# Softmax denominators: a copy on ScalarE and a reciprocal on VectorE in place of a logarithm and an exponential on ScalarE

## The diff under test

ScalarE no longer takes the logarithm of the denominators and the exponential of its negative; it copies the denominators from the PSUM bank into the numerators' partitions, once. VectorE then inverts them in place with its reciprocal instruction, directly ahead of the multiply that uses them. The semaphore of the logarithm now counts the copies, and the one of the inverse is raised by VectorE and waited for by VectorE itself.

```diff
@@ denominators(hp, a), on ScalarE
             e.wait_ge(sem["pv_mm"], NU * hp + a - NP0 + 1)
             if u >= 2:
                 e.wait_ge(sem["onum"], u - 1)
-            e.activation(out=rd[nlo:nlo + 64, :], in_=banks[6 + u % 2][dlo:dlo + 64, :], func=AF.Ln).then_inc(sem["ln_den"], 1)
-            e.wait_ge(sem["ln_den"], u + 1)
-            e.activation(out=rd[nlo:nlo + 64, :], in_=rd[nlo:nlo + 64, :], func=AF.Exp, scale=-1.0).then_inc(sem["rden"], 1)
+            e.activation(out=rd[nlo:nlo + 64, :], in_=banks[6 + u % 2][dlo:dlo + 64, :], func=AF.Copy).then_inc(sem["den"], 1)
@@ gated(hp, a), on VectorE
             cols = slice(r * 512, (r + 1) * 512)
+            e.wait_ge(sem["den"], u + 1)
+            e.reciprocal(out=rd[lo:lo + 64, :], in_=rd[lo:lo + 64, :]).then_inc(sem["rden"], 1)
             e.wait_ge(sem["rden"], u + 1)
             if u >= 2:
                 e.wait_ge(sem["uT"], u - 1)
```

More of the change, by code:

```diff
@@ L33 @@
     "v_ones", "item_mm", "sq", "nrm_mm", "ln_q", "rstd_q", "qk", "vt", "turn_mm", "v",
-    "sz1", "s_mm", "pexp", "pmask", "pv_mm", "ln_den", "rden", "onum", "uT",
+    "sz1", "s_mm", "pexp", "pmask", "pv_mm", "den", "rden", "onum", "uT",
     "end_norm", "end_conv", "end_l0",
```

## What the kernel has to compute

```python
o, lse = dilated_window_group(q, k, v, window, dilation, slopes)   # for each of 3 groups
wts = jax.nn.softmax(jnp.stack(lses), axis=0)
o = jnp.sum(wts[..., None] * jnp.stack(outs), axis=0)
...
return (o * jax.nn.silu(z)) @ w_out
```

## Baseline

| | before |
|---|---|
| median of 3 runs | 1644.09 us (1641.04 to 1646.74) |
| profiled execution: time, span of the slowest core | 1643.72 us, 1642.1 us |
| spans of the 8 cores | 1634.7 to 1642.1 us, granted TensorE clock 0.940 to 0.943 of full |
| busy over the span: TensorE, ScalarE, VectorE, GpSimd | 1377.5, 850.7, 743.8, 275.7 us |
| attention, 1090 to 1190 us: TensorE, ScalarE, VectorE busy | 94.76, 79.87, 62.22 us of 100, TensorE's clock 1.00 |
| one unit, 1163.48 to 1171.33 us (7.85 us): the same | 7.66, 6.29, 5.23 us |
| a unit with heavier scalings, 1124.13 to 1132.04 us (7.91 us): the same | 7.71, 6.29, 6.23 us |

### Profiler output for the unedited kernel

How to read it: one execution, slowest core, us unless ns; L and a number is a source line. 1 busy time by engine, 2 the same in 40 slices (tenths; PEclk the granted TensorE clock), 3 DMA queues, 4 the chain that set the end, 5 groups by cost and what they waited for, 6 DMA issues and landing times.

```text
span 1642.1 us, 28226 instructions; the slowest of 8 cores (1634.7 to 1642.1 us)
## 1 busy us (share of the span) xinstructions
PE 1377.5 (84%) x9472; PEld 748.3 (46%) x9472; DVE 743.8 (45%) x1236; ACT 850.7 (52%) x1401; POOL 275.7 (17%) x443
## 2 busy tenths in 40 slices
PE   0345799999999747768999999999999999999879
PEld 0122344444444213334565655556555565555534
DVE  1030011111111755513575665656656567565843
ACT  3050111111111525565788787777877877788620
POOL 2010633322210554421000000000000000000400
PEclk9656899999999878979999999999999999999979
DMA  9928311001130110004032220322203222020423
GB/s 206 183 25 130 45 20 20 10 11 20 20 49 0 49 54 0 1 1 68 8 47 43 43 40 8 47 43 44 40 7 49 40 44 40 13 45 5 149 96 154
DMA packets 48649, 78.59 MB, mean 48 GB/s; under 512 B 11520, under 2 KB 23552, under 8 KB 48512
## 3 DMA queue, kind: packets, MB, share of 16 engines
q0 software_dynamic: 35696, 43.06, 18.2%
q1 hardware_dynamic: 12816, 33.73, 6.2%
HBM read 107.78 MB, written 12.06 MB: 73 GB/s over the span
## 4 chain that ended last, share of the span: by engine, by line
PE 69%; ACT 10%; DMA 7%; issue 7%; DVE 4%; POOL 2%; ACTq 0%; DVEq 0%; POOLq 0%
PE bank L483 23%; PE bank L400 13%; DMA arena<-ada_w 7%; PE bank L470 5%; PE bank L511 4%; PE bank L560 4%; PE bank L381 3%; PE bank L384 3%; PE bank L450 3%; PE bank L534 3%; PE bank L430 2%; PE bank L529 2%; DVE arena L864 2%; ACT arena L685 1%; ACT arena L580 1%
## 5 line engine op out<-in xcount | busy, mean ns | idle before, releaser
L483 PE MATMUL bank<-hT,arena 128*128 128x512 bf16 x2048 | 506.9, 381 | 0.5 <-ACT hT L602 0.5
L483 PEld LDWEIGHTS bank<-hT,arena 128*128 128x128 bf16 x2048 | 200.1, 100 | 184.2 <-issue 3.6
L400 PE MATMUL bank<-arena 128*128 128x512 bf16 x992 | 218.5, 379 | 14.3 <-DVE arena L832 14.3
L716 ACT ACTIVATE arena<-bank 128x512 bf16<-128x512 f32 (+1 forms) x320 | 179.7, 562 | 30.8 <-PE bank L511 30.5
L685 ACT ACTIVATE arena<-bank,epsb 128x512 f32<-128x512 f32 x192 | 132.1, 688 | 110.4 <-PE bank L450 110.4
L920 DVE SCALAR_TENSOR_TENSOR arena<-bank,gq,arena 128x512 bf16<-128x512 f32 x96 | 84.7, 882 | 161.0 <-ACT arena L688 160.9
L400 PEld LDWEIGHTS bank<-arena 128*128 128x128 bf16 x992 | 95.8, 97 | 134.3 <-issue 18.0
L511 PE MATMUL bank<-arena 128*128 128x256 bf16 (+1 forms) x768 | 118.9, 250 | 22.7 <-ACT arena L716 22.5
L470 PE MATMUL bank<-arena,hT 128*128 128x128 bf16 x2048 | 135.1, 219 | 0.0
L688 ACT ACTIVATE arena<-arena 128x512 f32<-128x512 f32 x192 | 121.1, 631 | 17.9 <-ACT arena L685 0.4
L470 PEld LDWEIGHTS bank<-arena,hT 128*128 128x128 bf16 x2048 | 125.2, 106 | 8.1
(11 more groups left out here) (102 smaller groups left out, 1689.1 us busy)
## 6 DMA issues: line engine op xcount, KB each, us to landing
arena<-w POOLq DMA_DIRECT2D x88, 256.0 KB, 5.1
arena<-ada_w POOLq DMA_DIRECT2D x6, 2048.0 KB, 32.6
xs<-x SPq DMA_DIRECT2D x16, 512.0 KB, 28.1
arena<-wo SPq DMA_DIRECT2D x16, 512.0 KB, 3.5
y<-xs SPq DMA_DIRECT2D x16, 512.0 KB, 2.7
arena<-w POOLq DMA_DIRECT2D x8, 512.0 KB, 6.5
uT_keep<-arena SPq DMA_DIRECT2D x28, 128.0 KB, 1.9
hT<-uT_keep SPq DMA_DIRECT2D x7, 512.0 KB, 8.1
```

Of the source, the lines that this page charges most:

```text
L400: mm = e.matmul(banks[pc][:, :], lhsT=diag[sl][:, k, :], rhs=ub[sl][:, r_, 8 + c_:520 + c_], start=(k == 0), stop=(k == KW - 1))
L483: mm = e.matmul(banks[b][:, :], lhsT=w[:, dc, :], rhs=hT[:, dc, r * 512:(r + 1) * 512], start=(dc == 0), stop=(dc == 7))
L716: e.activation(out=dst, in_=banks[5][:, 0:tot], func=AF.Exp).then_inc(sem["pexp"], 1)
```

## A guess before measuring

It took TensorE as pacing units at 7.85 us before and VectorE after: a mean of 5.5 us, a 3.4 us reciprocal and some 0.3 us of waits, about 9.2 us; 64 units add 83 us, so 1727; predicted 1725 us, range 1665 to 1785.

## Timing with the edit

Change in run time: +5.0%.

The changed kernel takes 1725.87 us (median of 8 runs, 1724.87 to 1729.03); its time is 1.0504 times that of the kernel before, 95% interval 1.049 to 1.0518. That is some 82 us more. (Of every kernel here the disturbed runs, in which the cores of one die run at a lower clock, are left out.)

The account below looks back on a forecast made before the run.

Parts of the forecast that it names:

- The length of the reciprocal, from the one of 4 elements: VectorE, attention stage: 178 ns for 4 elements gives 5 to 7.5 ns an element, 2.7 to 4.0 us for 512.
- the rival with about 1637 us: VectorE: 178 ns are fixed cost, 512 elements take about 0.7 us and fit into idle time; chance of faster 0.07.
- VectorE becomes the limit wherever units run: Attention units: with 3.4 us added VectorE needs 8.6 us in light periods, 9.6 in heavy ones, against 7.85.
- It is the amount of work, not its place: Mask-first run's theory: VectorE's work limits units, 8.6 to 9.0 us with projections; 1715 to 1728 us in all.
- The saving on ScalarE is worth almost nothing: ScalarE, 64 units: dropping the 0.63 us exponential saves 40 us, none on the path that sets the end.
- 64 units at 1.3 us each, 83 us: Attention stage: each unit takes about 9.2 us, 1.3 us more; times 64 this is 83 us, so 1727 us.
- the mean of 5.5 us: VectorE's assumed mean work in a unit without the reciprocal, across light and heavy periods; some 0.3 us of waits added.

## Afterwards

### Why the prediction was right

The prediction was 1725 us, and the time is 1725.87 us. The main cause of the outcome is the one it named: VectorE's reciprocal takes 3.34 us for 512 columns, 64 times, and with it VectorE has more to do in a unit than TensorE. (A unit is one head and 512 of its tokens, whose values are divided by their denominators. Each of the eight pairs of heads has eight units, and beside the units of all pairs but the last one TensorE also runs projections of the next pair.) With the reciprocal alone taken out the kernel takes 1638.37 us, 0.33% less than before the change; so the 214.0 us of reciprocals cost some 87 us, and the rest of the change gives back about 5.

- *The length of the reciprocal, from the one of 4 elements.* Estimated at 2.7 to 4.0 us, reckoned with 3.4; measured 3.34 us. Working back from 178 ns at 4 elements, with the fixed part of small operations beside it, was enough to tell it from the 0.7 us that other operations of 512 columns take, on which the rival with about 1637 us rested. The Trainium skill ("VectorE: DVE Perf Modes", "First, the fixed hardware budget") describes it as an iterative divide with a repeat count of 8, and the trace agrees in direction, with 3.34 us where a multiply of the same shape took 0.69. With the clock of 0.96 GHz that the Trainium skill gives for VectorE ("VectorE: DVE Perf Modes", "Specifications"), and the repeat count read as eight cycles for each element, an estimate is 4.3 us for 512; the 3.34 us measured are less, and the measurement decides.
- *VectorE becomes the limit wherever units run.* Right for the seven pairs with projections, not for the last. Between two reciprocals in a pair from the middle VectorE is busy for 8.41 of 8.82 us, where it was 5.23 of 7.85; the sum forecast 5.2 + 3.4 = 8.6 us of work and some 0.3 us of waits that stay, and 0.34 us at the two dependent multiplies stayed. TensorE's waits for a mask, the multiply on VectorE that must come ahead of TensorE's values, grew from 2.4 to 63.9 us.
- *It is the amount of work, not its place.* Shown for the pairs with projections. With the mask put ahead of the reciprocal the kernel took 1721.85 and 1725.38 us: the wait moved to another mask and the unit stayed at 8.70 us. With the reciprocal cut to 256 columns (1.745 us) it took 1654.22 us, and a middle pair took 54.8 us, no more than the 54.9 of the kernel before. So beside projections VectorE's idle time took the first half of the reciprocal for nothing, and the second half cost all of the 7.5 us that a middle pair lost: a threshold, as work against TensorE's pace has it.
- *The saving on ScalarE is worth almost nothing.* Right within a small term: about 5 us of the 40 us that ScalarE no longer works.
- *64 units at 1.3 us each, 83 us.* The total was right, its parts were not. In the pairs with projections a unit lost 7.5 / 7 = 1.07 us, some 60 us for 56 units in place of 73; the heavier scalings, which the mean of 5.5 us (between 5.2 and 6.2) takes for three units in ten, come in one of the seven periods. The last pair was not singled out, and its eight units lost 21.2 us in place of about 10. There no projections of a next pair run beside the units, so the reciprocal stands in a chain that was short before: in the last five periods a unit took 4.2 to 5.0 us and now takes 7.4 to 7.8. One round of this chain in the changed kernel, and behind it the same four matmuls in the kernel before:

```profile
1634.62 3.35 DVE L962 RECIPROCAL arena<-arena 64x512 f32<-64x512 f32 x1 [1.33 <-ACT arena L725]
1638.13 0.68 DVE L966 TENSOR_TENSOR arena<-bank,arena 64x512 f32<-64x512 f32 x1 [0.17 <-DVE arena L962]
...
1639.60 0.41 DVE L945 TENSOR_TENSOR arena<-arena 128x512 bf16<-128x512 bf16 x1
...
1640.16 1.01 PE L534 MATMUL bank<-arena 128*128 128x128 bf16 x4 [3.21 <-DVE arena L945]
...
1641.32 0.59 ACT L725 ACTIVATE arena<-bank 64x512 f32<-64x512 f32 x1 [3.73 <-PE bank L534]
...
1642.01 3.35 DVE L962 RECIPROCAL arena<-arena 64x512 f32<-64x512 f32 x1 [1.33 <-ACT arena L725]
```

```profile
1566.80 0.60 PE L534 MATMUL bank<-arena 128*128 128x128 bf16 x4
```

VectorE is not full here: from the fourth unit on it idles for 1.33 us or more ahead of each reciprocal until the copy of the next denominators (L725) is there. The copy waits for the values (L534), the values for their mask (L945), and the mask stands behind the reciprocal. Here, unlike beside projections, its place counts: with the mask ahead of the reciprocal the last pair took 50.1 us in place of 60.7, with VectorE busy for 46.94 of 50.00 us. A smaller part is TensorE's granted clock, 0.65 of full over the last pair where it was 0.83: the four matmuls took 1.01 us where they took 0.60, which as an estimate from these two rows is some 0.4 us of the 3.0 us that a unit lost. With the logarithm and the exponential put back for the last pair alone the kernel took 1703.31 and 1704.53 us, about 22 us less. That the two errors cancelled is chance.

### What to carry to other kernels

An operation may go to an engine that looks idle only as far as its idle time in one period of the pipeline reaches: here 7.85 - 5.23 = 2.62 us stood against 3.34 us, and beside projections half of the operation fitted in for nothing. Where the engine has no time left, another order of its work does not help (a unit of 8.70 us with the mask ahead of the reciprocal); where it has time left, it does (the last pair, 60.7 to 50.1 us). The operation's length has to be read from a row of its own kind, since a reciprocal of 512 columns took nearly five times as long as a multiply of the same shape (3344 against 689 ns). The advice of the Trainium skill ("ScalarE: Activation LUTs", "What it computes") to use VectorE for reciprocals is about ScalarE's own Reciprocal function; here a logarithm and an exponential on ScalarE, 1.22 us together, were the cheaper way. The end of a pipeline, where the work that hid an engine's load has run out, is to be priced apart.

### What the runs showed of the hardware

VectorE's reciprocal, f32 on 64 partitions, took 3344 ns for 512 columns and 1745 ns for 256. By these two it goes by its columns at (3344 - 1745) / 256 = 6.25 ns each, with a fixed part of 1745 - 256 x 6.25 = 145 ns; by that 4 columns would be 170 ns, and 178 were measured (on 128 partitions). Whether it takes the same on 128 partitions as on 64 was not measured at this length.
